# Summing conv-tile squares on VectorE ahead of the statistics matmul, and two reorderings on ScalarE

**Profile.** One profiled execution on the slowest core, in us unless ns is written; L12 is line 12 of the kernel. 1 busy time (PEld: TensorE's weight loads), 2 busy tenths in 40 slices (PEclk: granted clock), 3 DMA queues, 4 the chain that ended last, 5 costly groups with the idle time before them and its releaser, 6 DMA issues.

```text
span 3118.5 us, 54459 instructions; the slowest of 8 cores (3112.0 to 3118.5 us)
## 1 busy us (share of the span) xinstructions
PE 3053.6 (98%) x18808; PEld 1688.7 (54%) x18808; DVE 1873.8 (60%) x2902; ACT 1188.3 (38%) x1832; POOL 529.7 (17%) x726
## 2 busy tenths in 40 slices
PE   7999999999999999999999999998999999999998
PEld 3444444555455545555777777764555545555556
DVE  4575666662486258624466665667765587548744
ACT  2333333440344044402445454556442354224421
POOL 0000000000000000002666666673000000000000
PEclk9999999999999999999999999999999999999999
DMA  9243131544256435543101010141634556444523
GB/s 205 103 108 118 64 120 63 104 127 101 51 129 171 90 57 135 149 110 113 22 17 30 15 31 15 24 116 35 131 75 129 121 102 150 131 110 88 148 70 73
DMA packets 68168, 292.32 MB, mean 94 GB/s; under 512 B 10304, under 2 KB 43968, under 8 KB 48704
## 3 DMA queue, kind: packets, MB, share of 16 engines
q0 software_dynamic: 16224, 124.26, 22.0%
q1 hardware_dynamic: 49968, 147.35, 14.5%
q10 hardware_dynamic: 1712, 17.23, 1.4%
HBM read 329.93 MB, written 81.58 MB: 132 GB/s over the span
## 4 chain that ended last, share of the span: by engine, by line
PE 87%; DVE 5%; issue 2%; ACT 2%; DMA 2%; POOL 0%; DVEq 0%; ACTq 0%; SPq 0%; POOLq 0%
PE bank L942 18%; PE bank L950 18%; PE bank L972 16%; PE bank L1151 10%; PE bank L846 7%; PE bank L1158 5%; PE bank L1027 3%; PE bank L1183 2%; PE bank L1209 2%; PE bank L861 2%; PE bank L1098 1%; DMA A_x<-x_tiles 1%; DMA vecs_sb<-vecs 1%; DVE A_t L1689 1%; DVE A_t L1692 1%
## 5 line engine op out<-in xcount | busy, mean ns | idle before, releaser
L942 PE MATMUL bank<-F_xn,F_w 128*128 128x458 bf16 (+2 forms) x3168 | 677.0, 357 | 5.4 <-DVE F_t L1834 3.7
L950 PE MATMUL bank<-F_xn,F_w 128*128 128x456 bf16 (+2 forms) x3168 | 676.1, 357 | 0.0
L972 PE MATMUL bank<-F_a,F_wd 128*128 128x456 bf16 (+2 forms) x2640 | 512.3, 355 | 0.0
L942 PEld LDWEIGHTS bank<-F_xn,F_w 128*128 128x128 bf16 x3168 | 309.0, 98 | 311.1 <-issue 13.7
L950 PEld LDWEIGHTS bank<-F_xn,F_w 128*128 128x128 bf16 x3168 | 310.0, 98 | 301.3
L1423 ACT ACTIVATE F_t<-F_t 128x456 f32<-128x456 f32 x378 | 220.2, 582 | 596.4 <-DVE F_t L1834 596.2
L972 PEld LDWEIGHTS bank<-F_a,F_wd 128*128 128x128 bf16 x2640 | 257.2, 97 | 250.3 <-issue 0.2
L1873 DVE TENSOR_TENSOR F_a<-bank,F_t 128x456 bf16<-128x456 f32 x378 | 238.9, 632 | 223.8 <-ACT F_t L1423 222.3
L1151 PE MATMUL bank<-C_hn,C_w 128*128 128x512 bf16 x1536 | 360.7, 379 | 2.3 <-DVE C_kt L2017 2.3
L846 PE MATMUL bank<-A_xn,A_wci 128*128 128x458 bf16 (+2 forms) x1728 | 345.3, 358 | 9.1 <-ACT A_c L1298 4.4
L456 POOL DMA_DIRECT2D F_w<-ffn_up x66 | 35.0, 531 | 1634.4 <-PE bank L950 1430.9
(11 more groups left out here) (143 smaller groups left out, 2612.2 us busy)
## 6 DMA issues: line engine op xcount, KB each, us to landing
F_w<-ffn_up POOLq DMA_DIRECT2D x66, 1024.0 KB, 8.6
F_wd<-ffn_down POOLq DMA_DIRECT2D x24, 1408.0 KB, 10.8
F_x<-x_d SPq DMA_DIRECT2D x15, 1832.0 KB, 7.5
x_d<-A_x ACTq DMA_DIRECT2D x9, 1832.0 KB, 5.8
x_d<-F_x SPq DMA_DIRECT2D x9, 1832.0 KB, 9.1
A_x<-x_tiles SPq DMA_DIRECT2D x8, 1832.0 KB, 12.3
x_d<-D_xs SPq DMA_DIRECT2D x6, 1832.0 KB, 6.8
C_w<-attn_qkv POOLq DMA_DIRECT2D x12, 768.0 KB, 6.9
```

What stands on the lines that cost most here:

```text
L942: mm = e.matmul(bank[cu % 2][:, 0:n + 2], lhsT=w[:, c, q * 128:(q + 1) * 128], rhs=b["xn"][:, c, m0:m0 + n + 2], start=(c == 0), stop=(c = ...
L950: mm = e.matmul(bank[UB[cu % 3]][:, 0:n], lhsT=w[:, c, (2 + q) * 128:(3 + q) * 128], rhs=b["xn"][:, c, 1 + m0:1 + m0 + n], start=(c == 0), ...
L972: mm = e.matmul(bank[DB[u % 3]][:, 0:n], lhsT=b["wd"][wn % 2][:, c, q * 128:(q + 1) * 128], rhs=b["a"][:, c, m0:m0 + n], start=(c == 0), s ...
```

**Timings so far.**

| | before |
|---|---|
| time, median of 3 runs | 3367.9 us (3120.31 to 3425.76) |
| the profiled execution's own time | 3120.74 us |
| its span, slowest core | 3118.5 us (cores 3112.0 to 3118.5) |
| granted TensorE clock, mean | 0.997 to 0.998 on every core |
| PE busy | 3053.6 us, 98% |
| DVE (VectorE) busy | 1873.8 us, 60% |
| ACT (ScalarE) busy | 1188.3 us, 38% |
| POOL (GpSimd) busy | 529.7 us, 17% |
| chain that ended last | PE 87%, DVE 5%, issue 2%, ACT 2%, DMA 2% |

**Computes.**

```python
def rmsnorm(x, w):
    xf = x.astype(jnp.float32)
    y = xf * lax.rsqrt(jnp.mean(xf * xf, axis=-1, keepdims=True) + EPS)
    return (y * w.astype(jnp.float32)).astype(x.dtype)

def short_conv_mixer(xn, w_in, conv_w, w_out):
    b_g, c_g, h = jnp.split(xn @ w_in, 3, axis=-1)
    return (b_g * dwconv3(c_g * h, conv_w)) @ w_out

def reference(x, norm_w, ...):
    for i in range(DEPTH):                      # DEPTH = 2
        j = i // N_MIXERS
        h = rmsnorm(x, norm_w[i, 0])
        if i % N_MIXERS == 0:
            x = x + short_conv_mixer(h, conv_in[j], conv_w[j], conv_out[j])
        else:
            x = x + dilated_attention(h, attn_qkv[j], attn_out[j], rel_bias)
        h = rmsnorm(x, norm_w[i, 1])
        x = x + conv_ffn(h, ffn_up[i], ffn_conv_w[i], ffn_conv_b[i], ffn_down[i])
    return rmsnorm(x, final_norm)
```

**Patch.** The second norm's statistics of tiles 0 to 7 of the conv stage are summed over the eight chunks by seven VectorE additions for each tile (`dve_A_sum`: the first three between the additions of the output projection, four around blocks 1 and 2 of the same round), the last of which writes bf16 into chunk 0; TensorE then does one matmul with ones on that chunk. The ninth tile keeps its eight matmuls. The square of the next tile's input is done in two halves, behind the tap of block 1 and behind the copy of block 2, where it stood as one instruction behind the tap of block 0. The matmuls of both statistics stand one bank later, and Ln and Exp of the second norm ahead of the tap of block 4. At the seam to the second FFN, the last inverse moves from between the squares of tile 2 to behind the first unit's tap.

```diff
--- before.py
+++ after.py
@@ -132,7 +132,7 @@
         A_t = ring(177792, 3, 1856, "A_t", [128, AW], F32)
         a_x = [sem(f"A_x{i}_in") for i in range(3)]
         a_so = [sem(f"A_x{i}_out") for i in range(3)]
-        a_sq2, a_st2, a_ln2, a_rs2, a_h = (sem("A_" + n) for n in ("sq2", "st2", "ln2", "rs2", "h"))
+        a_sq2, a_st2, a_ln2, a_rs2, a_h, a_ch = (sem("A_" + n) for n in ("sq2", "st2", "ln2", "rs2", "h", "ch"))
         a_ho = [sem(f"A_h{i}_out") for i in range(2)]
         a_wci = [sem(f"A_wci{i}_in") for i in range(5)]
         a_x0b = sem("A_x0_upper_in")
@@ -800,10 +800,14 @@
 
 
         def pe_A_stats2(e, i):
-            e.wait_ge(a_sq2, 2 * i + (2 if i < NA - 1 else 1))
+            e.wait_ge(a_sq2, 2 * i + 1)
             e.wait_ge(a_ln, min(i + 3, NA))
             if i >= NA - 2:
                 e.wait_ge(a_ln2, i)
+            if i < NA - 1:
+                e.wait_ge(a_ch, 7 * (i + 1))
+                e.matmul(bank[7][:, 0:a_sz[i]], lhsT=ones[:, :], rhs=a_hn(i)[:, 0, :], start=True, stop=True).then_inc(a_st2, 1)
+                return
             for c in range(KC):
                 mm = e.matmul(bank[7][:, 0:a_sz[i]], lhsT=ones[:, :], rhs=a_hn(i)[:, c, :], start=(c == 0), stop=(c == KC - 1))
             mm.then_inc(a_st2, 1)
@@ -813,7 +817,7 @@
                 if i == 0:
                     e.wait_ge(s_ini, 1)
                 else:
-                    e.wait_ge(a_sq, i + 2)
+                    e.wait_ge(a_sq, 2 * i + 2)
                     e.wait_ge(a_ln, i)
                 if i >= 3:
                     e.wait_ge(a_ln2, i - 2)
@@ -833,9 +837,9 @@
                 if ti == 0 and k in (0, 1, 2, 4, 6):
                     e.wait_ge(a_wci[(0, 1, 2, 2, 3, 3, 4, 4)[k]], 16)
                 for j in range(3):
-                    if ti and (k, j) == (4, 0):
+                    if ti and (k, j) == (4, 1):
                         pe_A_stats2(e, ti - 1)
-                    if ti + 1 < NA and (k, j) == ((3, 0) if ti else (6, 0)):
+                    if ti + 1 < NA and (k, j) == ((3, 1) if ti else (6, 0)):
                         stats(ti + 1)
                     u = 24 * ti + 3 * k + j
                     if u >= 5:
@@ -1261,7 +1265,7 @@
             e.activation(out=A_rstd2[:, 0:T], in_=A_rstd2[:, 0:T], func=AF.Exp, scale=-0.5).then_inc(a_rs2, 1)
 
         def act_A(e):
-            def sq(i):
+            def sq(i, h=0):
                 e.wait_ge(a_x[i % 3], 16 * (i // 3 + 1))
                 W = a_sz[i] + 2
                 if i == 0:
@@ -1269,8 +1273,9 @@
                     e.wait_ge(a_x0b, 16)
                     e.activation(out=A_sq[:, 4:8, 0:W], in_=A_x[0][:, 4:8, 0:W], func=AF.Square).then_inc(a_sq, 1)
                     return
-                e.wait_ge(a_st, i)
-                e.activation(out=A_sq[:, :, 0:W], in_=A_x[i % 3][:, :, 0:W], func=AF.Square).then_inc(a_sq, 1)
+                if h == 0:
+                    e.wait_ge(a_st, i)
+                e.activation(out=A_sq[:, 4 * h:4 * h + 4, 0:W], in_=A_x[i % 3][:, 4 * h:4 * h + 4, 0:W], func=AF.Square).then_inc(a_sq, 1)
 
             def fin(i):
                 W = a_sz[i] + 2
@@ -1307,22 +1312,25 @@
                     copy_c(k)
                     if ti and k == 1:
                         act_A_sq2(e, ti - 1, 1)
+                    if ti and k == 2 and ti + 1 < NA:
+                        sq(ti + 1, 1)
                     if ti and k == 3 and ti + 1 < NA:
                         fin(ti + 1)
+                    if ti and k == 4:
+                        act_A_fin2(e, ti - 1)
                     tap(k)
-                    if ti and k == 3:
-                        act_A_fin2(e, ti - 1)
+                    if ti and k == 1 and ti + 1 < NA:
+                        sq(ti + 1, 0)
                     if ti == 2:
                         if k == 0:
                             e.wait_ge(c_bias, 16)
                         e.activation(out=A_eb[:, 3 * k:3 * k + 3, :], in_=A_bias[:, 3 * k:3 * k + 3, :], func=AF.Exp).then_inc(c_eb, 1)
                     if ti and k == 0:
                         act_A_sq2(e, ti - 1, 0)
-                        if ti + 1 < NA:
-                            sq(ti + 1)
                         store(ti - 1)
                     if ti == 0 and k == 3:
-                        sq(1)
+                        sq(1, 0)
+                        sq(1, 1)
                     if ti == 0 and k == 5:
                         fin(1)
             wait_h_out(e, NA - 3)
@@ -1398,6 +1406,7 @@
                             tap(U, mi)
                     else:
                         tap(0, 0)
+                        act_inverse(e, 3, 7)
                         act_D_fin(e, 2)
                         tap(1, 0)
                     if li == 0 and mi == 0:
@@ -1628,7 +1637,6 @@
             act_inverse(e, 3, 6)
             act_D_sq(e, 2, 0)
             act_D_sq(e, 2, 1)
-            act_inverse(e, 3, 7)
             act_D_sq(e, 2, 2)
             act_D_sq(e, 2, 3)
 
@@ -1651,6 +1659,16 @@
 
                     e.wait_ge(a_h, i + 1)
                     e.tensor_copy(out=A_ends[:, :, i // 3 - 1:i // 3], in_=a_hn(i)[:, :, 0:1]).then_inc(a_end, 1)
+
+        def dve_A_sum(e, i, k):
+
+            h = a_hn(i)
+            T = a_sz[i]
+            e.wait_ge(a_sq2, 2 * i + (1 if k < 3 else 2))
+            if k:
+                e.wait_ge(a_ch, 7 * i + k)
+            e.tensor_tensor(out=h[:, 0, :] if k == 6 else A_rstd2[:, 0:T], in0=h[:, 0, :] if k == 0 else A_rstd2[:, 0:T],
+                            in1=h[:, k + 1, :], op=ALU.add).then_inc(a_ch, 1)
 
         def dve_A(e):
             e.memset(ones[:], 1.0).then_inc(s_ini, 1)
@@ -1707,8 +1725,10 @@
                 if ti:
                     for oc in range(KC):
                         add(ti - 1, oc)
-                        if second and oc < 2:
-                            dve_A_norm2(e, ti - 2, (6 + oc,))
+                        if second and 1 <= oc < 3:
+                            dve_A_norm2(e, ti - 2, (5 + oc,))
+                        if oc >= 5:
+                            dve_A_sum(e, ti - 1, oc - 5)
                 if ti == 4:
 
                     e.wait_ge(c_ebo, 16)
@@ -1734,8 +1754,12 @@
                         apply(1, c)
                     conv(7)
                     continue
+                dve_A_sum(e, ti - 1, 3)
+                dve_A_sum(e, ti - 1, 4)
                 gate(2)
+                dve_A_sum(e, ti - 1, 5)
                 conv(2)
+                dve_A_sum(e, ti - 1, 6)
                 gate(3)
                 if nxt:
                     apply(ti + 1, 0)
```

**Outcome.** Run time stayed within half a per cent, down by 0.47%.

| | before | after |
|---|---|---|
| time | 3118.88 to 3121.05 us | 3104.5, 3104.95, 3106.8 us |
| ratio after / before | | 0.9953, 95% interval [0.9939, 0.9966] |
| span, slowest core | 3118.5 us | 3103.4 us |
| span, mean of the 8 cores | 3114.8 us | 3101.0 us |
| mean granted TensorE clock | 0.997 to 0.998 | 0.998 to 0.999 |

The change makes the kernel 0.47% faster. The profiled executions took 3120.74 us before and 3104.95 us after, 15.8 us less.

A forecast was written before the change was run, and what follows sets the result against it. TensorE was taken to bound the kernel, busy 3053.6 of 3118.5 us. Gains of 11.9 + 4 + 2.6 + 1.7, or 20 us, less 2, give 18 off 3120.7: 3103 us, range 3093 to 3114.

The forecast's parts named there:

- four gains: Conv stage and seam: 11.9 us from matmuls, 4 from the load wait, 2.6 from the seam wait, 1.7 from the clock.
- 2 us for new waits: Whole kernel: 2 us taken off the 20 us sum for new short waits, leaving 18 us.
- the main term: Conv stage, second norm's statistics: 56 of 72 TensorE matmuls go, 15.3 x 56/72, or 11.9 us saved.
- The additions are hidden: Conv stage: VectorE's pauses within a tile take up 56 additions, 4.4 us a tile, 35 us in all.
- The rival in which the additions set the pace: Conv tiles: VectorE limits, 35 us of additions show against 20 gained, 3136 us; slower by over 2% had chance 0.02.
- The step that failed: Conv stage: splitting and delaying the squares removes most of 4.4 us in three waits before TensorE's copy, say 4 us.
- The seam: Seam to second FFN: moving the last inverse behind the first tap saves about 2.6 us of wait, plus 1.7 of clock.
- the low clock behind it: Seam, after the wait: granted clock 0.61 over 4.4 us; without the wait that loss, 1.7 us, goes too.

**Why the prediction was right, and where it was not.**

Forecast was 3103 us, 0.6% faster, from four gains that add to 20 us, less 2 us for new waits. The kernel took 3104.5 to 3106.8 us, 0.47% faster; 15.8 us went from the time of the profiled execution and 13.7 us from the mean span of the cores. The direction, the class and the main term hold. One of the four gains came as forecast, two were smaller, and one did not come.

**The main cause: 56 matmuls fewer on an engine that is 98% busy.** The conv stretch here is the time from TensorE's first to its last matmul of the conv output projection, in the mean of the cores. With the additions, the new orders (squares in halves and later, statistics one bank later, the second norm's last pieces one addition later) and the seam move left in, and only the eight matmuls a tile put back, it took 436.0 us, against 425.6 with the change and 436.5 before; that kernel ran in 3117 us. So 10.5 to 10.8 of the 13.7 us are the matmuls. Less TensorE's waits behind the late load, the stretch was 435.0 us before, 434.6 with the eight matmuls put back and 423.8 with the change.

**That term was mis-sized: 11.9 us forecast, 10.5 to 10.8 measured.** The forecast divided a group's busy time, 15.3 us, by its 72 matmuls, 213 ns each. But a matmul begins before the one ahead of it has ended. In core 7 of the kernel before:

```profile
210.50 1.71 PE L808 MATMUL bank<-A_h,ones_sb 128*128 128x454 bf16 x8
212.05 1.14 PE L846 MATMUL bank<-A_xn,A_wci 128*128 128x458 bf16 x5
```

A set of eight was busy 1.71 us and the next began 1.55 us after its start, and what removing one saves is the 194 ns from start to start. For 56 that is 10.9 us. The Trainium skill, page "TensorE: Matmul & The Clock Gate", section "Back-to-back issue gap", gives N / 2.4 + 2.5 ns between the starts of isolated matmuls at the full clock, an estimate of 192.5 ns for 456 columns; the 193 ns measured by putting the matmuls back agrees. The same section says that in a sustained stream the spacing is well below this formula, about 131 ns at 512 columns. That is not so in this kernel: in its streams of 24 and more the starts are about 195 ns apart (24 matmuls of 458 columns in 4.68 us from 205.82 on, same core).

**The additions are hidden, as forecast.** VectorE got 35.0 us of additions, and its busy share went from 60 to 61%. The last addition of a tile ended 3.3 us ahead of the matmul that reads it, even in a tile whose load was late. A kernel with the new orders but without additions had a conv stretch of 436.7 us, one with additions and eight matmuls 436.0. The rival in which the additions set the pace, 3136 us, is ruled out. The Trainium skill, page "VectorE: DVE Perf Modes", section on the TRN2 errata, gives (N + 151) / 0.96 ns for an fp32 addition of two tensors, an estimate of 632 ns for 456 elements; the trace has 625.

**The step that failed: the split squares were to take ScalarE's wait for the late load away from in front of TensorE, 4 us.** ScalarE's own wait for the loads did fall, from 47.9 to 13.0 us in the mean of the cores, and the copy that TensorE had waited for is in time. But TensorE now waits for the second half of those squares: 1.75 us in the mean where it had waited 1.54, and 3.4 us where it had waited 4.4 on the core the forecast was read from. With the new orders alone the conv stretch did not move, 436.7 against 436.5 us. There were two errors in it. The wait of one core in one execution was taken for a property of the kernel: core 7 waited 4.4 us, the mean core 1.54, two cores not at all, and in another kernel with the same conv stage core 7 did not wait and core 3 waited 2.9 us. And the diff was read for when the squares start and not for when their load is asked for. The second norm's last piece, one addition of the output projection later than before, is what frees the load's buffer. With the last two pieces put back, the load is asked for 1.4 us earlier, the wait fell to 0.61 us and the stretch to 424.2 us.

**The seam: 4.3 us forecast, 3.5 measured with that move alone.** The forecast was 2.6 us for the wait and 1.7 for the low clock behind it. The seam stretch runs from TensorE's first statistics matmul there to the first matmul of the last down projection. The wait is gone, and it was worth 2.8 us: that much the stretch fell on the one core whose clock had stayed at 1.00. The step that was mis-sized is the clock. On core 7 it had made sixteen matmuls 1.7 us longer, but it fell on seven of the eight cores only, and there it cost the stretch 0.6 to 1.0 us, since TensorE at full clock stands 0.6 to 0.7 us longer at the first taps of the second FFN (2.4 or 2.5 us in three waits against 1.8 in two).

**The 2 us taken off for new waits** named no mechanism. The four gains fell 6.5 us short of their sum in the mean core: 1.1 to 1.4 us by the matmuls, some 4 by the load's wait that came back, 0.8 at the seam, and 0.5 in the middle stretch, whose cause was not looked for. The allowance covered a third of that. That the forecast lies only 2 us from the measured time has luck in it too: the slowest core before happened to be the one with the longest waits for the load, and the slowest core's gain was 15.1 us where the mean core's was 13.7.

**What to carry to other kernels.**

Where TensorE is the limit, price a removed matmul from start to start in the timeline, not by a group's busy time over its count; eight matmuls of ones on eight chunks can become seven hidden additions and one matmul if VectorE has room between the squares and the statistics. When a wait for a load is moved off one instruction, look for who needs the loaded data next, and for what frees the buffer that the load goes into: a consumer set one step later makes the load one step later. Read a wait on all cores before giving it a price, since loads land at different times on each. And before adding the price of a low clock to that of a wait, look whether the engine has another wait soon behind it that a lower pace only fills.

**What the runs showed of the hardware.**

After TensorE had stood for 2.8 us at the seam, its granted clock on core 7 fell to 0.50, the lower of its two levels, 1.2 GHz, but not at once (windows of the kernel before, core 7):

```profile
2143.20:2144.00 0.80, 0.80 (x5) 0.99 0.00 0
2144.20:2147.40 3.20, 3.20 (x10) 0.50 0.00 0
```

The weight loads of the same core show the low level too:

```profile
2144.33 0.15 PEld L1121 LDWEIGHTS bank<-F_xn,ones_sb 128*128 128x128 bf16 x1 [0.23 <-issue]
2144.71 0.15 PEld L1121 LDWEIGHTS bank<-F_xn,ones_sb 128*128 128x128 bf16 x1 [0.23 <-issue]
```

They come every 0.38 us, twice the 0.19 us between matmuls elsewhere. The six loads before them, from 2143.17 on, still took 0.93 us together, so the clock fell only after TensorE had begun again. The sixteen matmuls behind the wait took 1.7 us longer than at full clock.

Such a fall did not follow every wait. Between 76 and 3050 us of the six kernels' traces, eight cores each, TensorE has 24 waits of 2.0 us or more: 16 of 2.8 us at the seam (the kernel before and the one with the new orders alone) and 8 of 2.0 to 2.95 us in the conv stage. Behind 11 of the 16 and 5 of the 8 the clock fell, the shortest of these waits 2.00 us; behind the others it stayed at 1.00. The five in the conv stage are on one core each of five of the kernels, so they weigh alike in the means of the conv stretch. Behind none of the shorter waits, up to 1.95 us, did it fall. The Trainium skill, page "TensorE: Matmul & The Clock Gate", section "What's actually happening", has the same two levels and lays the lower one to a lack of recent activity. These traces agree in that the clock fell only behind a wait, and it never fell at the seam in the four kernels in which the inverse had been moved and the wait was gone; the length of the wait alone does not tell whether it falls.
